# Weight loads of an eight-core decoder layer: every second slab issued by ScalarE on its own DMA queue

### What does this kernel compute?

```python
mod = (silu(c) @ w_mod + b_mod).reshape(bsz, 6, d)         # w_mod 1024 x 6144
h = modulate(rmsnorm(x, g_mix), shift1, scale1)
z = h @ w_in                                               # 1024 x 6144
u_a, v_a, x_b, bg_c, cg_c, h_c, gate_logits = split_cols(z)
y_a = gmlp_branch(gelu(u_a), gelu(v_a), ...) @ w_pa        # 512 x 1024
y_b = pool_branch(x_b, pool_w, pool_scale) @ w_pb          # 512 x 1024
y_c = conv_branch(bg_c, cg_c, h_c, conv_w) @ w_pc          # 512 x 1024
g = sigmoid(gate_logits).reshape(bsz, seq, 3, d)
merged = g[:, :, 0] * y_a + g[:, :, 1] * y_b + g[:, :, 2] * y_c
x = x + gate1 * (merged @ w_o)                             # 1024 x 1024
h = modulate(rmsnorm(x, g_ffn), shift2, scale2)
a, b = split(h @ w_13)                                     # 1024 x 5632
x = x + gate2 * ((silu(a) * b) @ w_2)                      # 2816 x 1024
return rmsnorm(x, g_final)
```

### What was edited?

The slabs are numbered from 0 in the order of the stream. Slabs 25, 27, ... 87 (32 of them) are issued by ACT on ACT's hardware queue; SP issues the others, with the same waits as before, and skips these. ACT issues slab n + 8 when it comes to slab n in its own order of work, ahead of the split of that slab (for mod and direct slabs, on which ACT does no work on the weights, where they stand in the stream). Before it issues slab m it waits until slab m - 11 has been used, as SP did. The helper functions `slot` and `source` give the addresses, which are the same as before.

```diff
--- before.py
+++ after.py
@@ -44,6 +44,8 @@
 KP = 2
 PIECE = KP * NB
 RING = 11
+TWO_QUEUES = 24
+BEHIND = 8
 SPLIT_RING = 6
 
 V_BMOD, V_GMIX, V_GFFN, V_GFIN, V_LNG, V_LNB, V_PSC, V_CONV, V_END = 0, 48, 56, 64, 72, 76, 80, 84, 96
@@ -246,6 +248,32 @@
                 return s_direct, (KD * b + k + rows) // KS
             return s_lo, before[b] + sum(k0 < k + rows for k0, _ in pieces(b))
 
+        def from_act(n):
+
+            return n >= TWO_QUEUES and n % 2 == 1 and n < len(slabs) - RING
+
+        def slot(n):
+
+            kind, b, k, rows = slabs[n]
+            return raw[:, n % RING, k % KS * NB:(k % KS + rows) * NB]
+
+        def source(n):
+
+            kind, b, k, rows = slabs[n]
+            if kind == "mod":
+                return d["w_mod"][b, k // KS][:, k % KS * NB:(k % KS + rows) * NB]
+            if kind == "direct":
+                return d["w_in"][b, k // KS]
+            if b < B_PROJ:
+                return d["w_in"][DIRECT + b, k // KS]
+            if b < B_WO:
+                return d["w_p"][b - B_PROJ, 0]
+            if b < B_UP:
+                return d["w_o"][b - B_WO, k // KS]
+            if b < B_DOWN:
+                return d["w_13"][b - B_UP, k // KS]
+            return d["w_2"][b - B_DOWN, :, k * NB:(k + rows) * NB]
+
         def taken(b):
 
             if b < B_PROJ:
@@ -266,29 +294,16 @@
 
         @block.sync
         def _(sp):
-            for n, (kind, b, k, rows) in enumerate(slabs):
+            for n in range(len(slabs)):
                 if n == 2:
                     sp.dma_start(early[:, :], d["early"]).then_inc(s_early, 16)
                 if n == 2 * FIRST_MOD:
                     sp.dma_start(late[:, :], d["late"]).then_inc(s_late, 16)
-                if n >= RING:
+                if n >= RING and not from_act(n):
 
                     sp.wait_ge(*freed(n - RING))
-                if kind == "mod":
-                    src = d["w_mod"][b, k // KS][:, k % KS * NB:(k % KS + rows) * NB]
-                elif kind == "direct":
-                    src = d["w_in"][b, k // KS]
-                elif b < B_PROJ:
-                    src = d["w_in"][DIRECT + b, k // KS]
-                elif b < B_WO:
-                    src = d["w_p"][b - B_PROJ, 0]
-                elif b < B_UP:
-                    src = d["w_o"][b - B_WO, k // KS]
-                elif b < B_DOWN:
-                    src = d["w_13"][b - B_UP, k // KS]
-                else:
-                    src = d["w_2"][b - B_DOWN, :, k * NB:(k + rows) * NB]
-                sp.dma_start(raw[:, n % RING, k % KS * NB:(k % KS + rows) * NB], src).then_inc(s_land[n % RING], 16)
+                if not from_act(n):
+                    sp.dma_start(slot(n), source(n)).then_inc(s_land[n % RING], 16)
             for q in range(2):
                 sp.wait_ge(s_out, q + 1)
                 at_q = slice(q * KW, (q + 1) * KW)
@@ -424,8 +439,21 @@
             todo[B_WO - 1, 1].append((copy_halves, B_WO - 1))
             todo[B_UP - 1, 3] = [(copy_halves, B_UP - 1)]
             todo[B_END - 1, len(pieces(B_END - 1)) - 1] = [(copy_halves, B_END - 1)]
+            def load(n):
+
+                act.wait_ge(*freed(n - RING))
+                act.dma_start(slot(n), source(n)).then_inc(s_land[n % RING], 16)
+
             for kind, b in STREAM:
+                starts = slab_starts(kind, b)
+                if kind != "split":
+                    for k in starts:
+                        if from_act(slab_of[kind, b, k] + BEHIND):
+                            load(slab_of[kind, b, k] + BEHIND)
                 for i in range(len(pieces(b)) if kind == "split" else 0):
+                    k = pieces(b)[i][0]
+                    if k in starts and from_act(slab_of[kind, b, k] + BEHIND):
+                        load(slab_of[kind, b, k] + BEHIND)
                     split_hi(b, i)
                     for step, *args in todo.get((b, i), ()):
                         step(*args)
```

### Where does the old version spend its time?

The page is one execution under the profiler, slowest core; times in us unless marked ns, Lnnn a source line. Parts: engine busy times, 40 slices in busy tenths (PEclk is TensorE's granted clock), DMA queues, the critical chain, the costliest instruction groups (busy, mean ns, idle before and its releaser), DMA issues.

```text
span 301.0 us, 2665 instructions; the slowest of 8 cores (298.0 to 301.0 us)
## 1 busy us (share of the span) xinstructions
PE 223.9 (74%) x862; PEld 159.8 (53%) x862; DVE 226.4 (75%) x320; ACT 149.3 (50%) x195; POOL 16.3 (5%) x25
## 2 busy tenths in 40 slices
PE   4221098698988948589997809939999999989852
PEld 1220045256463636478875707726888777746531
DVE  0667736648286688879767399799999999898884
ACT  3000245050330616359774353554899999786620
POOL 1010101000002010010003000010000000000000
PEclk9985568688886885658887756867889999999995
DMA  7999999999999999999999999999999999999951
GB/s 180 300 339 342 349 340 344 343 346 343 341 351 299 335 353 334 346 339 348 349 331 342 341 345 319 332 333 341 343 347 346 330 354 339 341 321 307 302 220 35
DMA packets 14848, 97.00 MB, mean 322 GB/s; under 512 B 1649, under 2 KB 1905, under 8 KB 4210
## 3 DMA queue, kind: packets, MB, share of 16 engines
q1 hardware_dynamic: 14832, 96.82, 95.6%
q10 hardware_dynamic: 2, 0.01, 0.0%
HBM read 96.56 MB, written 0.26 MB: 322 GB/s over the span
## 4 chain that ended last, share of the span: by engine, by line
DMA 35%; issue 34%; PE 21%; DVE 7%; SPq 1%; POOL 0%; POOLq 0%; ACT 0%; DVEq 0%; ACTq 0%
DMA raw<-in_w_in 29%; PE bank L761 12%; DMA raw<-in_w_mod 5%; PE bank L725 5%; PE bank L774 4%; DVE w_lo L496 2%; DVE raw L453 2%; SPq L291 1%; DVE part L571 1%; POOL rstd L326 0%; DVE merged L575 0%; DVE merged L571 0%; DVE merged L577 0%; DVE h L559 0%; SPq L271 0%
## 5 line engine op out<-in xcount | busy, mean ns | idle before, releaser
L496 DVE TENSOR_TENSOR w_lo<-raw,w_hi 128x1024 fp32r<-128x1024 f32 x118 | 140.9, 1229 | 38.7 <-ACT w_hi L368 38.3
L368 ACT ACTIVATE w_hi<-raw 128x1024 fp32r<-128x1024 f32 x118 | 120.3, 1052 | 72.8 <-DMA raw<-in_w_in 56.8
L761 PE MATMUL bank<-w_hi,h_hl 128*128 128x512 f32 x168 | 79.7, 474 | 22.0 <-DVE w_lo L496 14.5
L761 PE MATMUL bank<-w_lo,h_hl 128*128 128x512 f32 x168 | 74.6, 444 | 0.0
L453 DVE SCALAR_TENSOR_TENSOR raw<-raw,c_act 128x1024 f32<-128x1024 f32 x48 | 57.3, 1236 | 11.2 <-DMA raw<-in_w_mod 11.1
L761 PEld LDWEIGHTS bank<-w_hi,h_hl 128*128 128x128 f32 x168 | 37.3, 222 | 35.5 <-issue 21.1
L725 PE MATMUL bank<-raw,h 128*128 128x512 f32 x64 | 38.9, 776 | 19.6 <-DMA raw<-in_w_in 19.6
L761 PEld LDWEIGHTS bank<-w_lo,h_hl 128*128 128x128 f32 x168 | 37.6, 224 | 7.0 <-issue 0.8
L774 PEld LDWEIGHTS bank<-stack,halves 128*128 128x128 f32 x232 | 35.7, 223 | 4.2 <-ACT halves L382 1.6
L725 PEld LDWEIGHTS bank<-raw,h 128*128 128x128 f32 x64 | 15.4, 247 | 40.5 <-issue 35.6
L774 PE MATMUL bank<-stack,halves 128*128 128x64 f32 x232 | 34.3, 300 | 0.7 <-ACT halves L382 0.7
(11 more groups left out here) (102 smaller groups left out, 125.3 us busy)
## 6 DMA issues: line engine op xcount, KB each, us to landing
raw<-in_w SPq DMA_DIRECT2D x27, 1024.0 KB, 20.6
raw<-in_w_in SPq DMA_DIRECT2D x24, 1024.0 KB, 30.0
raw<-in_w_mod SPq DMA_DIRECT2D x22, 1024.0 KB, 28.0
raw<-in_w_p SPq DMA_DIRECT2D x6, 1024.0 KB, 30.5
raw<-in_w SPq DMA_DIRECT2D x12, 512.0 KB, 19.4
raw<-in_w_o SPq DMA_DIRECT2D x4, 1024.0 KB, 28.8
raw<-in_w_mod SPq DMA_DIRECT2D x4, 512.0 KB, 16.2
early<-in_early SPq DMA_DIRECT2D x1, 721.0 KB, 11.6
```

What stands on the lines that cost most here:

```text
L368: nc.scalar.activation(w_hi[:, (p - 1) % SPLIT_RING, 0:rows * NB], weight("split", b, k, rows), ACT.Copy)\
L496: nc.vector.tensor_tensor(w_lo[:, at_i, 0:rows * NB], weight("split", b, k, rows), w_hi[:, at_i, 0:rows * NB].bitcast(fp32), ALU.subtract) ...
L761: ins = nc.tensor.matmul(total[b % 2][:, :], stationary(b, k0 + k), w[:, at_i, k * NB:(k + 1) * NB], start=i == 0 and k == 0 and w is w_hi ...
```

### How long did it take before?

| | before |
|---|---|
| median of 3 runs | 302.94 us |
| the profiled execution | 302.75 us |
| span of its slowest core (core 0) | 301.0 us |
| spans of the 8 cores | 298.0 to 301.0 us |
| DVE busy | 226.4 us (75%) |
| PE busy | 223.9 us (74%) |
| ACT busy | 149.3 us (50%) |
| bytes moved, mean rate | 97.00 MB, 322 GB/s |
| issues of slabs by SP | 99 |

### What was predicted before the run?

The prediction took the weight stream and VectorE, almost level, to bound the kernel. From 302.94 us, -0.6 us for the rate and +0.1 us for ScalarE gave 302.4 us, range 298.0 to 306.5.

### Did it help?

The edit hardly moved the run time (+0.26%).

The changed kernel takes 303.21 us (median of 17 runs) beside 302.50 us for the kernel before on the same chip (17 runs): a ratio of 1.0026, 95% interval 1.0014 to 1.0038. That is 0.8 us slower (0.7 us by the medians). Two of the 17 runs after, 311.21 and 312.39 us, in which the cores of one die had a lower granted clock, are left out of the ratio. The forecast was 0.5 us faster; the time lies inside its range, the sign is wrong.

The account below looks back on a forecast made before the run.

Parts of the forecast that it names:

- What bounds the kernel: From about 75 us on, the weight stream and VectorE run almost level; the change removes no byte and no computation.
- ScalarE has room for 32 issues: Moving 32 issues of about 0.33 us from SP adds 10.5 us to ScalarE, busy 40.41 of 50; cost +0.1 us.
- A higher rate from two queues: From 75 to 197 us, hiding part of each packet's cost gives 2% more, 2.4 us; a quarter expected, -0.6 us.
- Eight slabs ahead keeps four in each queue, and a slab comes at most 3 us late: In the two-queue stream neither queue runs dry; one slab of each pair lands at most 3 us late, absorbed by the ring.
- The strongest way to the other side: Later landings and ACT's blocked issues start VectorE's full stretch 4 us later: 307 us; chance of over 1% slower 0.25.

### Why the prediction had the wrong sign

**What bounds the kernel: right.** The prediction said that the stream of weights and VectorE run almost level, and that no byte is removed. With all arithmetic left out, the stream alone took 295.95 us where the whole kernel took 303.03 us on that chip. The kernel is only 7.1 us longer than its weights alone. The stream's last landing moved by only 0.4 us, and VectorE, up to 11 us late for a time, has until then to catch up; so its end moves by 0.8 us.

**ScalarE has room for 32 issues: right.** They took 0.33 us each in the trace, and ACT is busy 40.09 of 50 us in its fullest stretch, beside 40.41 before. The +0.1 us that the prediction gave them was not measured by itself.

**A higher rate from two queues: wrong, and this was the only term of the forecast gain.** The prediction read 342 and 324 GB/s in two stretches as a fixed cost of each packet, let a second queue hide a part of it and gave this -0.6 us. With all arithmetic left out, the stream took 295.95 us on one queue and 297.30 us on two. In the changed kernel the core means of the time at which 50, 80 and 90 MB had come in are 150.9, 239.4 and 268.7 us, and 150.9, 239.6 and 268.8 us before. The engines were hardly ever out of work between 60 and 285 us, with a DMA share of 1.00 before and 0.98 to 1.00 after. There was no idle time in them for a second queue to fill. The Trainium skill says as much in "DMA: Bandwidth & Descriptors", section "Rules for kernel authors": spreading DMAs over the issuing engines does not help bandwidth and only saves sequencer time. The traces agree: 337 GB/s before and 336 after from 60 to 100 us, 344 and 341 from 100 to 150 us.

**Eight slabs ahead keeps four in each queue, and a slab comes at most 3 us late: wrong.** This is the step that hid the cost. (Slabs are numbered in the order of the stream; the odd ones from 25 to 87 go to ACT's queue.) When ACT took over, at 64 us, SP's queue already held slabs 17 or 18 to 24, each waiting for those before it. ACT's queue was empty. The engines then gave each queue half of what they moved, not each slab its turn: from 70 to 80 us, 171 GB/s went to SP's queue and 172 to ACT's (means of the cores, in packets of 8192 bytes on both), though SP's had 7 or 8 slabs under way and ACT's 2 or 3. Slab 25, issued at 64.0 us, landed at 75.4 us, and slabs 25, 27 and 29 had all landed before slab 22. From 150 us on core 5 had 1 to 4 slabs under way on ACT's queue and 3 to 5 on SP's. Three slabs at 3.1 us are 9.3 us, and slab 22 landed 9.4 us later than before (88.8 for 79.4 us). That the share goes by queue, however long each is, is shown best by the stream without arithmetic: 12.7 us from issue to landing on the queue with 2 slabs under way, 55.9 us on that with 9. The Trainium skill has the rule in "DMA: Bandwidth & Descriptors", section "Queues, rings and completion order": each DMA engine goes round the queues that have work, a packet at a time. The equal shares of 171 and 172 GB/s agree with it.

**The strongest way to the other side: the lateness right, its effect on the end and a part of its path wrong.** It had slabs land up to 3 us later where ScalarE waits for DMA, ACT's blocked issues hold its copies back, VectorE start its full stretch 4 us late and the end come at 307 us. VectorE was 4.7 us late at slab 56 against the profile of the kernel before, and some 7 us if the low granted clock of that profile is allowed for (an estimate). The end moved by 0.8 us. Most of the lateness is made up: a slab of the w_13 stretch lands every 3.1 us and costs VectorE 2.47 us. With the second queue in use only up to slab 47, on a chip with a slower stream, VectorE was 8.4 us late at slab 56 and the kernel took 307.76 us beside 307.79. A blocked issue did hold ACT back, for 3.7 us ahead of slab 51, until VectorE had freed slab 48:

```profile
181.19 3.90 ACT L383 ACTIVATE w_hi<-raw 128x1024 fp32r<-128x1024 f32 x4 [3.69 <-DVE raw L481]
```

This did no harm: VectorE was busy with slabs 49 and 50 until 185.8 us, and the copies of slab 51 were ready at 183.2 us. What made VectorE late is the late landing of the even slabs.

**The cause of the measured 0.26%.** The time did not fall because the bytes and their rate did not change. It rose because slabs on the short queue overtake slabs that are needed sooner: slab 25 landed 13.0 us earlier than before and slab 22 9.4 us later, and VectorE was 9 to 11 us late at slabs 22 to 29. VectorE's end is set by the later of two: the last landing plus 1.3 us, or VectorE's backlog; from the end of slab 56 VectorE took 90.8 us where it was quickest. In the kernel before it is the first on all eight cores (VectorE's last mod tile ended 1.2 to 1.4 us behind the last landing). In the changed kernel five cores are still so, and three end 2.2 to 2.5 us behind it, the slowest core of the chip among them. Two of the three, cores 6 and 7, were done with slab 56 so late that only 89.6 and 89.9 us were left until 1.25 us behind the last landing. The third, core 5, the slowest, had 91.9 us; it lost 1.2 to 1.4 us at each of slabs 74, 76 and 78, which landed 4 us after the odd slabs that are wanted behind them. The core mean of that last VectorE instruction is 293.38 us for 292.58, later by 0.80 us, of which 0.40 us come from a last landing at 291.68 for 291.28 us and the other half from the backlog (1.70 us behind the landing for 1.29 us). The whole change, timed once more on another chip, lost 0.36% (0.18 to 0.55%), with the two slowest cores 3.4 and 3.2 us behind their last landing; 88.7 and 89.0 us had been left to them. With the second queue in use only from slab 65 on, all cores ended 1.8 to 4.5 us behind and the loss grew to 0.88% (0.62 to 1.13%).

**What stays open.** The two halves of the 0.80 us come from one profiled execution of each kernel, and each is about as small as the spread between cores, so the split is not certain; that the backlog is there on the slowest cores was seen in both profiled executions of the change. The stream without arithmetic shows that the two-queue order costs 1.35 us by itself, of which in the profiled executions about half came behind the last landing, but not why. So a part of the 0.40 us in the last landing may be a cost of the second queue as such and not of the overtaking. Nor does any run show why the stretch with the half-size slabs moves fewer GB/s. A variant with two queues of equal length was not tried, and the second queue up to slab 47 and the full change were not timed on one chip.

### What carries over to other kernels?

Before moving loads to a second queue, look at the DMA share: at 1.00 the second queue moved no more bytes here, and what it changed was the order in which they came. Two queues with packets of one size shared the engines half and half, whatever each held, so the slabs of a new, short queue overtook slabs that waited in the long one. Count the slabs that will pass, times the time of one, and compare this with what the consumer has in hand there, and with the time that is left to it to catch up. Issues that are tied to a computing engine's place in its own work come late where that engine is held back: with issues four slabs ahead in place of eight, the kernel was 0.69% slower than with one queue (0.4% in the executions without a low granted clock). Compare the granted clocks of two profiles before reading how far one engine is behind another in them.

### What was not expected of the hardware?

In the stream alone the same 11 slots and the same bytes took 295.95 us on one queue and 297.30 us on two, though one of the two lands its 1 MB slabs in 12.7 us and the other in 55.9 us. Slab 25 landed 22.6 us earlier on two queues than on one and the even slabs up to 12.7 us later, with almost no change of the total.

The granted clock differs between the two profiled executions throughout, and PE's matmuls with it: those on `w_hi` with `h_hl` took 474 ns on average before and 457 ns after:

```profile
L761 PE MATMUL bank<-w_hi,h_hl 128*128 128x512 f32 x168 | 79.7, 474 | 22.0 <-DVE w_lo L496 14.5
...
L789 PE MATMUL bank<-w_hi,h_hl 128*128 128x512 f32 x168 | 76.8, 457 | 25.4 <-DVE w_lo L524 22.0
```

From 100 to 150 us it was 0.71 before (core 0) and 0.83 after (core 5), with PE busy 39.74 and 37.84 us. It is tempting to put this down to the change, but it is not shown. The mean over the cores was 0.81 in the profiled execution of the kernel before; in 40 other executions of the same kernel, on two other chips, it was 0.85 to 0.90, and in the 15 executions of the changed kernel that the ratio counts 0.86 to 0.88. What a low clock does is shown within one execution of the kernel that issues four slabs ahead: from the end of slab 44 to the end of slab 56 VectorE took 40.3 to 40.6 us on the four cores at 0.86 to 0.90, and 43.0 to 43.6 us on the four at 0.81 to 0.83. In the kernel before, at 0.76 to 0.84, it took 42.9 to 44.4 us and still ended 1.3 us behind its last landing.
